# Late output projection taken tile by tile, with two buffers for squares, and one scan chunk moved ahead of slab splits

**Trace summary.** One profiled execution on the slowest core, in us unless ns is written; L12 is line 12 of the kernel. 1 busy time (PEld: TensorE's weight loads), 2 busy tenths in 40 slices (PEclk: granted clock), 3 DMA queues, 4 the chain that ended last, 5 costly groups with the idle time before them and its releaser, 6 DMA issues. The chain is left out here.

```text
span 2121.9 us, 27704 instructions
## 1 busy us (share of the span) xinstructions
PE 2065.1 (97%) x10450; PEld 1715.2 (81%) x10450; DVE 1166.1 (55%) x1810; ACT 833.4 (39%) x1296; POOL 4.7 (0%) x29
## 2 busy tenths in 40 slices
PE   4999999999999999999999999999999989999998
PEld 2888888987777778888888888888888778888887
DVE  6555556687777754555566653333337954333333
ACT  4222222467666744322222342222226844222222
POOL 0000000000000000000000000000000000000000
PEclk8999999999999999999999999999999999999999
DMA  7655557445334323455567522233332113332322
GB/s 294 216 187 191 198 194 262 139 118 148 104 115 135 118 70 110 156 188 186 190 230 256 183 87 92 99 99 109 92 107 60 52 59 100 93 92 92 117 91 70
DMA packets 83218, 291.75 MB, mean 137 GB/s; under 512 B 8896, under 2 KB 11712, under 8 KB 83008
## 3 DMA queue, kind: packets, MB, share of 16 engines
q1 hardware_dynamic: 82848, 290.49, 42.0%
q10 hardware_dynamic: 288, 0.13, 0.0%
HBM read 288.36 MB, written 2.23 MB: 137 GB/s over the span
## 5 line engine op out<-in xcount | busy, mean ns | idle before, releaser
L232 PE MATMUL bank<-h_hi,w_hi_sb 128*128 128x512 f32 (+1 forms) x1984 | 758.4, 382 | 22.6 <-DVE h_lo L390 18.3
L234 PE MATMUL bank<-h_hi,w_lo_sb 128*128 128x512 f32 (+1 forms) x1984 | 745.9, 376 | 0.0
L233 PE MATMUL bank<-h_lo,w_hi_sb 128*128 128x512 f32 (+1 forms) x1984 | 745.7, 376 | 0.0
L227 DVE TENSOR_TENSOR w_lo_sb<-raw,w_hi_sb 128x1024 fp32r<-128x1024 f32 x356 | 421.6, 1198 | 112.2 <-ACT w_hi_sb L222 106.7
L232 PEld LDWEIGHTS bank<-h_hi,w_hi_sb 128*128 128x128 f32 x1984 | 373.8, 188 | 101.7 <-issue 22.9
L234 PEld LDWEIGHTS bank<-h_hi,w_lo_sb 128*128 128x128 f32 x1984 | 373.7, 188 | 68.6
L233 PEld LDWEIGHTS bank<-h_lo,w_hi_sb 128*128 128x128 f32 x1984 | 374.0, 189 | 66.8 <-issue 1.7
L222 ACT ACTIVATE w_hi_sb<-raw 128x1024 fp32r<-128x1024 f32 x356 | 353.9, 1027 | 69.7 <-PE bank L234 69.6
L232 PE MATMUL bank<-a_hi,w_hi_sb 128*128 128x512 f32 (+1 forms) x792 | 290.1, 366 | 0.0
L637 DVE TENSOR_TENSOR tmp<-tmp,bank 128x512 f32<-128x512 f32 x88 | 60.5, 688 | 417.8 <-ACT tmp L597 216.5
L234 PE MATMUL bank<-a_hi,w_lo_sb 128*128 128x512 f32 (+1 forms) x792 | 289.4, 365 | 0.0
(11 more groups left out here) (204 smaller groups left out, 1614.9 us busy)
## 6 DMA issues: line engine op xcount, KB each, us to landing
raw<-w_stream SPq DMA_DIRECT2D x356, 512.0 KB, 4.1
mod_raw<-w_mod SPq DMA_DIRECT2D x144, 512.0 KB, 4.6
first_mod<-w_mod SPq DMA_DIRECT2D x16, 512.0 KB, 14.6
sums<-sums_rows SPq DMA_DIRECT2D x7, 1024.0 KB, 8.6
decays<-decay_rows SPq DMA_DIRECT2D x8, 768.0 KB, 4.1
x_trunk<-x_in SPq DMA_DIRECT2D x1, 2048.0 KB, 10.5
trunk_out<-x_trunk SPq DMA_DIRECT2D x2, 512.0 KB, 2.8
trunk_out<-x_trunk SPq DMA_DIRECT2D x4, 256.0 KB, 2.1
```

The costliest lines, as they stand in the source:

```text
L227: nc.vector.tensor_tensor(w_lo_sb[:, s, 0:width], raw[:, s, 0:width], w_hi_sb[:, s, 0:width], ALU.subtract).then_inc(w_lo, 1)
L232: nc.tensor.matmul(ps, s_hi, m_hi, start=start, stop=False)
L233: nc.tensor.matmul(ps, s_hi, m_lo, start=False, stop=False)
L234: return nc.tensor.matmul(ps, s_lo, m_hi, start=False, stop=stop)
```

**Old kernel.**

- median time: 2125.81 us
- profiled execution: 2123.67 us, span 2121.9 us
- TensorE busy (matmul): 2065.1 us, 97%
- VectorE busy: 1166.1 us, 55%
- ScalarE busy: 833.4 us, 39%
- mean granted TensorE clock: 0.993

**Reference program.**

```python
def ssd_scan(x, dt, A, Bm, Cm):                       # per group: 4 heads, 4 chunks of 128
    ...
    CB = jnp.einsum("bclgn,bcsgn->bcgls", Cc, Bc)
    y_diag = jnp.einsum("bcgrls,bcsgrp->bclgrp", CB[:, :, :, None] * Lmat, X)
    chunk_states = jnp.einsum("bclgn,bcgrl,bclgrp->bcgrpn", Bc, decay_to_end, X)
    ...
    y_off = jnp.einsum("bclgn,bcgrpn,bcgrl->bclgrp", Cc, prev, jnp.exp(a_cs))

# layer 1, after the attention's heads o (512 x 1024)
y = o @ w_o + b_o
x = x + gm[:, None, :] * y
h = modulate(rmsnorm(x, ffn_norm_w[i, 1]), sh2, sc2)  # mean of squares over the 1024 features
x = x + FFN_HALF * g2[:, None, :] * swiglu(h, ffn_w_gu[i, 1], ffn_w_down[i, 1])
```

**Modification.** In the scan's group 1, ScalarE makes the decays of chunk 1 ahead of the first slab's high part, and VectorE does chunk 1's carry, parts, gather and decays ahead of that slab's low part. In the attention's late part, TensorE holds back the last head only for tiles 0 and 1, and takes tiles 2 to 5 one after another. The squares of tiles 0 to 5 alternate between the two halves of `tmp`; their sum is added one update later, and the cleared square and its empty addition are dropped. The split of slab 15 comes after the third tile, and those of slabs 16 and 17 (the next stage's first two) after all late updates.

```diff
@@ semaphore counts
         def ss_before(st):
-            return 9 * (st - 1) - (st > PAIR)
+            return 9 * (st - 1) - 2 * (st > PAIR)
@@ ssm_scalar, group
                 skip()
+                if g == 1:
+                    scan(1)
                 for c in range(NCH):
                     if c == 1:
                         z_copy(g, 1)
                     if c > 1 and not last:
                         next_conv(c - 2)
-                    if c:
+                    if c > 1 or c and g != 1:
                         scan(c)
                     prep_hi(act, n4, l0 + c + 4)
@@ ssm_vector, group
-                    if c:
+                    if c == 1 and g == 1:
+                        carry(0)
+                        mix_parts(1, 1)
+                        gather(0)
+                        mix_decays(1, 1)
+                        prep_lo(dve, n4, l0 + 4)
+                    elif c:
                         carry(c - 1)
                         gather(c - 1)
                         mix_parts(g, c)
                         mix_decays(g, c)
-                    prep_lo(dve, n4, l0 + c + 4)
+                    if c or g != 1:
+                        prep_lo(dve, n4, l0 + c + 4)
@@ att_tensor
             for k0, k1 in ((4, 7), (7, 8)):
-                for j in range(4):
+                for j in range(2):
                     late_steps(j, k0, k1)
-            for j in range(4, EARLY):
+            for j in range(2, EARLY):
                 late_steps(j, 4, 8)
@@ att_scalar
-            for j in range(DT):
-                if j in (2, 4, 6):
-                    prep_hi(act, n4, 14 + j // 2)
-                if j < EARLY:
-                    square(act, PAIR, j)
-                elif j == EARLY:
-                    pair_square_half(act, 0)
-                else:
-                    square_half(act, PAIR, 0)
+            for j in range(EARLY):
+                act.wait_ge(x_ready, x_before(PAIR) + j + 1)
+                nc.scalar.activation(tmp[:, j % 2, :], x[:, j, :], ACT.Square).then_inc(sq_ready, 1)
+                if j == 2:
+                    prep_hi(act, n4, 15)
+            pair_square_half(act, 0)
+            square_half(act, PAIR, 0)
+            prep_hi(act, n4, 16)
+            prep_hi(act, n4, 17)
@@ att_vector
             prep_lo(dve, n4, 14)
-            clear_sum(dve)
+            nc.vector.memset(sumsq[:, :], 0.0).then_inc(ss_step, 1)
             dve.wait_ge(early_added, EARLY)
-            for j in range(DT):
-                if j in (2, 4, 6):
-                    prep_lo(dve, n4, 14 + j // 2)
-                if j == DT - 1:
-                    dve.wait_ge(half_done, PAIR)
-                    update_half(dve, bank[5], mod[:, M_GMB, j:j + 1], 0)
-                    break
-                add_square(dve, PAIR, j)
-                if j == EARLY:
-                    dve.wait_ge(late_done, EARLY // 2 + 1)
-                    pair_update_half(dve, 0)
-                    continue
+            def add_late_square(j):
+                dve.wait_ge(sq_ready, ONE + x_before(PAIR) + j + 1)
+                dve.wait_ge(ss_step, ss_before(PAIR) + j + 1)
+                nc.vector.tensor_tensor(sumsq[:, :], sumsq[:, :], tmp[:, j % 2, :], ALU.add).then_inc(ss_step, 1)
+
+            for j in range(EARLY):
                 if j % 2:
                     dve.wait_ge(slab_used, RING + S_O + EARLY // 2 + j // 2 + 1)
                 else:
...
                 nc.vector.scalar_tensor_tensor(x[:, j, :], late[:, :], mod[:, M_GMB, j:j + 1], x[:, j, :],
                                                ALU.mult, ALU.add).then_inc(x_ready, 1)
+                if j:
+                    add_late_square(j - 1)
+                if j == 2:
+                    prep_lo(dve, n4, 15)
+            dve.wait_ge(late_done, EARLY // 2 + 1)
+            pair_update_half(dve, 0)
+            add_late_square(EARLY - 1)
+            dve.wait_ge(half_done, PAIR)
+            update_half(dve, bank[5], mod[:, M_GMB, DT - 1:DT], 0)
+            prep_lo(dve, n4, 16)
+            prep_lo(dve, n4, 17)
```

**Estimate beforehand.** TensorE, busy 97% of the span, was taken to bound the kernel; 5.9 + 1.8 - 0.4 + 1.7 = 9.0 us off the 2125.81 us median gave 2116.8 us, range 2113.8 to 2120.0.

**Effect.** The edit hardly moved the run time (-0.47%).

The kernel took 2114.06 us (median of six runs, 2113.69 to 2114.27) beside 2123.59 us for the kernel before, timed with it (median of six, 2123.02 to 2125.97): 9.5 us less, ratio 0.9953 with a 95% interval of 0.9941 to 0.9964. The runs of the kernel before lie in two groups about 2 us apart, and the median of 2125.81 us given at the start came from three runs of which two lay in the upper group.

A forecast was written before the change was run, and what follows sets the result against it.

The forecast's parts named there:

- The wait goes because VectorE's chain ends before TensorE comes: Attention's end: tile 6's half update ends near 1728, before TensorE asks, so its 5.9 us wait goes.
- The clock's term, 1.8 us: Work behind the attention's wait: without the pause it takes about 2.6 us instead of 4.4 us, 1.8 us more saved.
- The delay of the reciprocal root by the moved splits, 0.4 us: ScalarE, attention's end: splits of the next stage's first two slabs precede the root and may delay it 0.4 us.
- The scan, 1.7 us: Scan's group 1: chunk 1's decays end before TensorE's slab, chunk 2 has hardly any slack; 1.7 of 1.9 us saved.
- the base of the subtraction: Whole kernel: the summed gain of 9.0 us was taken from a median of 2125.81 us, giving 2116.8 us.
- The strongest way to a slower kernel: Next stage: late moved splits hold the norm, scan's pushed split costs its wait; about 2127 us; slower given 0.01.

**Why the prediction was right in its mechanism, and 2.7 us high in its time.**

**What was saved.** The main cause of the 9.4 us between the two traces is that TensorE no longer waits 5.9 us, at the attention's end, for VectorE's half update of tile 6, and no longer runs the work behind that wait at the lower clock, which cost 1.8 us more. The whole attention part alone, with the scan left as it was, took 2115.72 us against 2124.15. A further 1.5 us come from the scan: its wait of 1.9 us for chunk 1 is gone and one of 0.3 us for chunk 2 stands in its place. Together that is 9.2 us; 0.2 us are not accounted for.

**The wait goes because VectorE's chain ends before TensorE comes: confirmed.** The forecast put the end of tile 6's half update near 1728 on the time scale of the trace before, ahead of TensorE's arrival; it ended at 1726.54, which is 1728.06 there, and TensorE came 2.2 us later. It was also said that tile 0 done first, two buffers and moved splits do this together. The runs show what each is worth. With TensorE's order alone the chain of updates, squares, sums and splits stayed 18.6 us long and started 3.0 us earlier: 2.9 us of wait, 2120.57 us against 2124.25. With the slab splits moved alone it became 14.4 us but started as late as before: 1.75 us of wait, 2119.43 us against 2124.15. These waits are each of one execution. The order and the moved splits with one buffer took 2115.64 us, and two buffers with the moved splits in the old order 2116.04 us, against 2124.25, both without a wait. So either pair is enough, and the full change has one ingredient more than it needs. The moved splits are in both pairs; two buffers and the new order without them were not tried.

**The clock's term, 1.8 us: confirmed between the two traces.** Before, the work behind the wait ran at a mean granted clock of 0.60 and took 4.71 us; after, at 1.00, it took 2.91 us. The amount is not fixed: with only the scan's part changed the same wait of 5.9 us stood in the trace, and the work behind it took 4.25 us (mean granted clock 0.66), a price of 1.3 us. In the trace before, the clock stood at 0.50 for the first 3.7 us behind the wait, the lower of TensorE's two levels, 1.2 against 2.4 GHz: the products of 256 columns start 0.21 us apart there, and 0.12 us apart after the change. The Trainium skill, page "TensorE: Matmul & The Clock Gate", section "HAM oscillation — how this bites in real kernels", describes a kernel whose waits for DMA between groups of matmuls each make the next group start at the lower clock; the trace before agrees for the wait of 5.9 us, with 1.8 us for it.

**The delay of the reciprocal root by the moved splits, 0.4 us: not there.** The forecast took 0.4 us off because the splits of two slabs now stand in front of the root on ScalarE. The two splits ran on ScalarE from 1729.78 to 1731.77, and the root's first step started at 1731.67, 0.03 us behind the last sum of squares, just as before (1741.07 against 1741.03). The splits and the sum ended together, so there was no delay and next to no slack; this term measured zero.

**The scan, 1.7 us: the mechanism held, 1.5 us came.** Chunk 1's product of decays, put ahead of the slab splits, ended at 496.63, before TensorE's slab; chunk 2's came 0.3 us late, the hardly any slack that was named. With the scan part alone TensorE's wait fell to 0.2 us and the kernel took 2122.26 us against 2124.25.

**The step that failed is the base of the subtraction.** All terms were read from one profiled execution of 2123.67 us, and their sum of 9.0 us (the traces show 9.4) was taken from a median of 2125.81 us. Those are not the same execution. Timed beside the kernel after, the kernel before had a median of 2123.59 us: that is 2.2 of the 2.7 us. The other 0.5 us is the sum, 9.0 us forecast and 9.5 measured, with the 0.4 us for the root as the term most off. The kernel before has executions near 2123.9 and others near 2125.8 us: 11 of the 41 timed lie above 2125.4, and none between 2124.9 and 2125.4. Taken from the profiled execution, 9.0 us give 2114.7 us; measured were 2114.06. A likely reason for the upper group is in the scan: in two profiled executions with the scan's old order its 2.0 us wait was followed by a granted clock of 0.50 for 3.1 and 3.3 us, and everything behind came 1.7 to 1.9 us later. One of these two, with two buffers, the moved splits and TensorE's old order, took 2117.66 us and belongs to the upper of that kernel's own two groups (three executions near 2116.0, two near 2117.7 us). Of the kernel before, 35 timed executions have a mean granted clock on record: it is 0.992 in all nine of the upper group and 0.993 or 0.994 in the other 26. If the scan's wait makes the upper group, the scan part takes it away: its 10 runs alone spread over 1.9 us in one group and the full change's 6 over 0.6 us. That the upper group of the kernel before comes from the scan's wait is argued and not shown, as no execution of that group was profiled.

**The strongest way to a slower kernel** was that the moved splits come too late for the next stage. They did not: they ended on VectorE at 1733.21, before the norm's first operation at 1733.96, and the waits for low parts of slabs are 4.8 us after and 4.7 us before.

**What to carry to other kernels.**

When a fast engine waits at the end of another's chain, write down that chain's start and its length: each can be changed, the wait is what their sum exceeds, and once it is zero further ingredients give nothing. Work that nobody awaits yet (here the splits of later slabs) belongs behind such a chain. Price a wait of TensorE with the slower matmuls that may stand behind it, and subtract a sum read from a trace from that execution's own time, not from a median of others.

**What the runs showed of the hardware that was not expected.**

Short waits can be followed by a fall of TensorE's clock too: after 1.75 us of waiting it ran 1.5 us at full rate and then at least 3.0 us at a granted clock of 0.50; after 2.9 us, 1.1 us at full rate and 3.4 us at 0.51. A wait in the scan, of 2.0 us, was followed by the fall in two profiled executions; in four others, with the same program around it and waits of 1.8 to 2.0 us, the clock stayed at 1.00. A wait that is cut short but not removed can therefore keep the clock's price: with TensorE's order alone the same work behind the wait took 4.64 us in the profiled execution, against 4.71 before and 2.91 with no wait.

It may also make the time less even. With a wait of 1.75 or 2.9 us left at the attention's end, ten executions each spread over 3.6 and 3.5 us; with no wait there, six executions of the full change spread over 0.6 us, and five each of two kernels with the scan's old order over 0.4 us (five of the third such kernel lie in the two groups told above). The fall behind the scan's wait can make up to 1.9 us of the wide spreads; the rest must lie elsewhere. That the clock falls in some of these executions and not in others fits this spread and is not shown, as one execution of each was profiled.

The Trainium skill, page "TensorE: Matmul & The Clock Gate", section "What's actually happening", says that the gate follows how busy the array has been of late and knows two rates. The traces agree with two rates: products of 256 columns start 0.21 or 0.12 us apart, and the stretches above stand at 1.00 or 0.50.
